# A stream of weights: the rows of two neighbouring loads laid out in turns in HBM, and fourteen single slots at the end

## The edit

The slots of two neighbouring DMAs (four slots, 4 MB) are laid out as one block on the host: the 32 KB of one partition lie together, first the 16 KB of the first DMA, then the 16 KB of the second. Each DMA thus reads 128 rows of 16 KB whose starts are 32 KB apart, with the neighbour's rows in the gaps. The single slots keep their layout. Since the number of paired slots has to be a multiple of four, the tail has fourteen single slots, and 118 DMAs of two slots remain.

```diff
-TAIL = (1,) * 12
+TAIL = (1,) * 14
 IN_FLIGHT = 3
...
                 at = s % RING
-                rows_in = w[s * P:(s + n) * P, :].rearrange("(p q) m -> p q m", q=n)
+                if n == GROUP:
+                    two = s - g % 2 * GROUP
+                    rows_in = w[two * P:(two + 2 * n) * P, :].rearrange("(p h q) m -> h p q m", h=2, q=n)[g % 2]
+                else:
+                    rows_in = w[s * P:(s + n) * P, :].rearrange("(p q) m -> p q m", q=n)
...
-    parts = []
-    for s, n, _ in fetches(len(stream)):
+    parts, single = [], len(stream) - len(TAIL)
+    for s in [*range(0, single, 2 * GROUP), *range(single, len(stream))]:
+        n = 2 * GROUP if s < single else 1
         parts.append(np.stack([shared[name][i] for name, i in stream[s:s + n]], axis=1).reshape(n * P, SLOT))
```

## The computation

```python
h = rms_norm(x, norm_mix_pre)                       # x: 512 x 2048
z = h @ w_in                                        # 2048 x 3328, split among four mixers
y_a, y_b, y_d = ...                                 # mixer (512 x 512) @ its own 512 x 2048 weight
y_c = multiscale_pool(zc, c_w_map, c_scale)
merged = sum(sigmoid(h @ w_gate[i] + b_gate[i]) * y_i for i in range(4))   # w_gate: 4 x 2048 x 2048
x = x + rms_norm(merged @ w_o, norm_mix_post)
gu = rms_norm(x, norm_ffn_pre) @ w_ffn_in           # 2048 x 11264
f = (silu(gu[..., :5632]) * gu[..., 5632:]) @ w_ffn_out   # 5632 x 2048
x = x + rms_norm(f, norm_ffn_post)
```

## Baseline

| what | value |
|---|---|
| time, median of 2 | 806.04 us (805.92 to 806.16) |
| profiled execution: its time, its span | 804.09 us, 802.3 us |
| spans of the eight cores | 798.0 to 802.3 us |
| mean granted TensorE clock, die 0 and die 1 | 0.843 and 0.887 |
| PE busy (slowest core) | 629.1 us, 78% |
| DVE, ACT, POOL busy | 16%, 11%, 0% |
| moved by DMA | 265.65 MB, mean 331 GB/s |
| chain that ended last | DMA 71%, PE 24%, DVE 3%, ACT 1%, issue 1% |

### One profiled run, no edit

How to read it: one execution, slowest core, us unless ns; L and a number is a source line. 1 busy time by engine, 2 the same in 40 slices (tenths; PEclk the granted TensorE clock), 3 DMA queues, 4 the chain that set the end, 5 groups by cost and what they waited for, 6 DMA issues and landing times.

```text
span 802.3 us, 6116 instructions; the slowest of 8 cores (798.0 to 802.3 us)
## 1 busy us (share of the span) xinstructions
PE 629.1 (78%) x2633; PEld 243.6 (30%) x2633; DVE 128.2 (16%) x295; ACT 88.4 (11%) x158; POOL 3.2 (0%) x9
## 2 busy tenths in 40 slices
PE   2999988778888877776797676778788866788777
PEld 2454432222222222222233232323233232323235
DVE  3029420210040013004711000010100000000001
ACT  2001241110110011012120000010100000000011
POOL 1000000000000000000000000000000000000000
PEclk9999997877877899999789997877777799877777
DMA  8999999999999999999999999999999999999995
GB/s 258 332 330 335 335 330 339 334 340 339 337 340 343 340 339 341 345 337 342 336 341 330 340 342 342 336 344 341 339 337 337 343 335 338 343 338 339 307 314 187
DMA packets 20088, 265.65 MB, mean 331 GB/s; under 512 B 2239, under 2 KB 2239, under 8 KB 3165
## 3 DMA queue, kind: packets, MB, share of 16 engines
q1 hardware_dynamic: 19728, 263.73, 97.5%
q10 hardware_dynamic: 333, 1.53, 0.7%
HBM read 264.72 MB, written 0.52 MB: 331 GB/s over the span
## 4 chain that ended last, share of the span: by engine, by line
DMA 71%; PE 24%; DVE 3%; ACT 1%; issue 1%; DVEq 0%; SPq 0%; ACTq 0%
DMA ring<-weights 70%; PE psum L757 7%; PE psum L735 7%; PE psum L744 4%; PE psum L960 3%; DMA x<-x_window 1%; DVE stats L504 1%; PE psum L770 0%; PE psum L912 0%; ACT mixers L336 0%; DVE h_tok L631 0%; DVE ht_region L656 0%; DVE x L660 0%; PE psum L927 0%; PE psum L985 0%
## 5 line engine op out<-in xcount | busy, mean ns | idle before, releaser
L757 PE MATMUL psum<-ring,cmap_region 128*64 128x512 f32 x704 | 198.4, 718 | 58.3 <-DMA ring<-weights 57.3
L757 PE MATMUL psum<-ring,ht_region 128*64 128x512 f32 x576 | 160.5, 673 | 39.2 <-DMA ring<-weights 39.2
L960 PE MATMUL psum<-ring,mixers 128*64 128x256 f32 x704 | 100.5, 451 | 28.7 <-ACT mixers L336 16.6
L757 PEld LDWEIGHTS psum<-ring,cmap_region 128*64 128x64 f32 x704 | 58.7, 160 | 191.7 <-issue 126.3
L757 PEld LDWEIGHTS psum<-ring,ht_region 128*64 128x64 f32 x576 | 48.3, 150 | 139.8 <-issue 70.7
L336 ACT ACTIVATE mixers<-psum 64x512 f32<-64x512 f32 (+3 forms) x66 | 34.7, 529 | 416.5 <-PE psum L757 343.0
L960 PEld LDWEIGHTS psum<-ring,mixers 128*64 128x64 f32 x704 | 59.5, 161 | 66.3 <-ACT mixers L336 20.5
L735 PE MATMUL psum<-ring,ht_region 128*128 128x512 f32 (+1 forms) x160 | 64.9, 567 | 0.8 <-DVE ht_region L537 0.8
L624 DVE TENSOR_TENSOR g_sum<-psum,g_tmp 64x512 f32<-64x512 f32 x16 | 10.9, 683 | 214.6 <-ACT g_tmp L336 214.6
L744 PE MATMUL psum<-ring,mixers 128*64 128x512 f32 x128 | 37.9, 751 | 9.1 <-ACT mixers L336 6.7
L688 DVE TENSOR_TENSOR mixers<-psum,mixers 64x512 f32<-64x512 f32 x11 | 7.5, 682 | 230.7 <-ACT mixers L336 230.7
(11 more groups left out here) (118 smaller groups left out, 179.2 us busy)
## 6 DMA issues: line engine op xcount, KB each, us to landing
ring<-weights SPq DMA_DIRECT2D x119, 2048.0 KB, 38.4
ring<-weights SPq DMA_DIRECT2D x11, 1024.0 KB, 10.0
x<-x_window SPq DMA_DIRECT2D x1, 1024.0 KB, 9.0
cmap_region<-pool_map ACTq DMA_DIRECT2D x1, 1024.0 KB, 15.9
ring<-weights SPq DMA_DIRECT2D x4, 256.0 KB, 7.5
out<-h_tok SPq DMA_DIRECT2D x2, 256.0 KB, 2.1
vecs<-vectors ACTq DMA_DIRECT2D x1, 410.0 KB, 9.2
rows<-spread_rows ACTq DMA_DIRECT2D x1, 60.0 KB, 11.3
```

The source lines that it names most:

```text
L757: last_mm = mm(psum[half, bank, :], lhs[:, k, OWN], slot[:, i * NW:i * NW + NW], start=k == 1 or (k == 0 and bias_row is None), stop=k >= ...
L960: last_mm = mm(psum[half, c, 0:HW], f_t[:, j % 2, i, :], slot[:, at:at + HW], start=j == 0 and i == 0, stop=j == FC - 1 and i == SLOT_KT - 1)
```

## Forecast, written ahead of the run

The prediction took the weight stream, at a full DMA share, to bound the kernel. It summed 806.04 us before, 0 for the row addresses and 0.3 us for the tail to 806.4 us, range 798 to 818, with 0.78 for within 2%.

## Measured

| | before | after |
|---|---|---|
| time, median | 805.51 us (803.61 to 806.2, 13 runs) | 802.95 us (802.0 to 805.21, 14 runs) |
| profiled execution: its time, its span | 804.09, 802.3 us | 802.0, 800.1 us |
| spans of the cores | 798.0 to 802.3 us | 797.5 to 800.1 us |
| q1 share of 16 engines | 97.5% | 97.7% |

A forecast was written before the change was run, and what follows sets the result against it.

The forecast's parts named there:

- The bound: Whole kernel: the weight stream sets the time, its queue holding the 16 DMA engines busy for 97.5% of the span.
- 73 to 74 us of PE: From 400 to 700 us: PE busy 73 to 74 us of 100, so PE has room if rows come faster.
- The failed step: Paired part, 248 MB: only the next row's address moves, from 16 KB to 32 KB away; priced at 0 us.
- The condition of the step: Paired part: the stream's rate holds at about 339 GB/s; each per cent is worth some 7.3 us.
- The tail: Tail, two single slots more: 0.13 us lost for each slot of 1.05 MB, 0.3 us for two.
- PE piece of 5.74 us: End behind the last slots: 5.74 us of PE and what follows, said to stay.
- The strongest way to the other side: Paired stream: HBM serves jumps less well, 339 to 328 GB/s, 24.5 us longer, 831 us; slower by over 2% got 0.14.
- mirror image: Paired stream: requests of many engines spread better, at most a few per cent before PE limits; faster by over 2% got 0.08.

## Review

### Why the prediction was wrong

**The bound was right.** The prediction said that the weight stream sets the time at a full DMA share. After the change the queue still fills 97.7% of the sixteen engines' span. (Its 73 to 74 us of PE in each 100 us from 400 to 700 us leave out the middle stretch: from 500 to 600 us PE was busy for 81.3 us, at a granted clock of 0.76. The room was smaller than said, and the sum doesn't hang on it.) In the experiments the time follows the last landing mark of the last weights: it came at 784.2 to 784.7 us in the three traced kernels with contiguous loads and no gain (794.2 to 794.7 us), and at 779.5 to 781.4 us in the four with wider row distances (788.3 to 791.2 us).

**The failed step: the address of the next row was priced at 0 us.** The prediction said that no byte and no row is removed, only the address of the next row moves from 16 to 32 KB away, and set this term to 0 us if the rate holds. With 0.3 us of loss for the tail it forecast 806.4 us, a little slower than the 806.04 us then known; measured were 802.95 us against 805.51 us. The main cause of these 2.6 us (ratio 0.9974) is the layout, rows of one load 32 KB apart in place of 16 KB: with the layout alone the kernel took 789.76 us beside 794.25 us for the kernel before on the same chip (ratio 0.9946, 0.9932 to 0.9961), and the fourteen single slots alone gave nothing (794.3 us). The neighbour's rows in the gaps are not needed for most of it: with the same 32 KB distance and gaps that nobody reads the kernel took 791.2 us beside 794.27 us (ratio 0.9958, 0.9943 to 0.9973). The condition of the step, that the rate holds, was nearly met: from 20 to 700 us the layout alone streamed at 343.1 GB/s, contiguous loads with fourteen single slots at 342.25 GB/s. A quarter of a per cent of the rate is some 1.9 us, and the rest isn't in the mean rate.

**It took the sixteen engines as one.** The prediction reasoned with a mean rate. Each of the sixteen DMA engines leaves a landing mark for its part of a load, and TensorE waits for the last of them. In the traces on the experiments' chip the first and the last mark of a load of contiguous rows lie 4.2 us apart in the first 200 us and 7.9 us from 400 to 600 us (two other contiguous kernels had 7.5 and 8.9 us there); with two loads in turns 2.9 and 6.5 us (5.8 us in another such kernel), with four 2.8 and 4.7 us. The kernels keep only three loads in flight at the end. With that limit taken out of both layouts, the mean mark of the last slot came 3.1 us earlier in turns of two, and the last mark followed it by 2.4 us in place of 3.9 us; the kernel took 790.41 us in place of 794.67 us. In the first measurement, before and after the change, slot 200 shows both terms, but smaller: the mean mark came 0.7 us earlier and the last mark 1.5 us.

**The tail was priced at 0.3 us of loss, and no loss shows.** Fourteen single slots alone gave 794.3 us beside 794.25 us, which can't tell 0.3 us from nothing (the interval is some 1 us to either side). Twenty-six gave 794.24 us (ratio 1.0003, 0.999 to 1.0015), at most 1.2 us more, where the prediction's 0.13 us a slot would make fourteen further slots cost 1.9 us. That price came from the rate behind 760 us against the middle, but the stretch holds a part of the dip in which the engines are brought together once, however long the tail is. With the limit of three in flight removed the time was the same, 794.67 beside 794.27 us. The prediction also took a PE piece of 5.74 us for work behind the last slots; it starts at 780.3 us, while the last slot lands in the mean at 793.7 us. This changed nothing in the sum, as the end was only said to stay.

**The strongest way to the other side did not come.** It was that HBM would serve each jump less well, at 328 GB/s and 831 us. The small gain goes the way of the prediction's mirror image, requests of the many engines that spread better, which had no term in the sum. Whether the requests do spread better isn't shown.

The Trainium skill, "DMA: Bandwidth & Descriptors", section "Latency and other measured facts", gives slower DMA copies of [128 x 16 KiB] tiles for row pitches of 512 KiB and more, at large powers of two, and calls its explanation, aliasing of HBM channels by the streams of the partitions in lock-step, an inference. No run here goes to such distances. This case's runs agree that the row distance alone changes the time, and show that from 16 to 32 and 64 KB it does not hurt: 794.25, 789.76 and 788.3 us. The Trainium skill, "HBM Reference", section "Specifications (TRN2)", gives about 358 GB/s for each core when both cores of a pair stream; the 338 to 344 GB/s of the traces lie a little below it.

**What stays open.** Why a wider distance evens the packets out isn't shown: the traces have no address and no HBM bank. The mean packet of 16 KB is the same to 0.3 ns before and after the change and with the tail alone and the layout alone; without the limit of three in flight it is 1.6 ns shorter in turns. From all packets of that last pair, the sixteen engines are busy for 771.7 us contiguous (15253 x 765.9 ns + 1676 x 397.1 ns, over 16) and 769.7 us in turns (15253 x 764.3 + 1676 x 391.9), while the last slot lands at 784.7 and 780.1 us: 2.0 us less of busy time and 2.6 us less of engines without work or not yet at work. Open too is why the gain was 0.26% where the kernel before took 805.51 us and 0.54% for the layout alone on the chip where it took 794.25 us. The whole change was not run on the latter, so that the layout is the cause of the 2.6 us is carried over from there.

### What to carry to other kernels

When a stream of large loads sets the time, the layout of the rows over the addresses is worth a try even if no byte and no packet changes: it cost nothing on the device, and here the layouts with 32 or 64 KB between the rows of a load gained 0.3 to 0.7% over rows end to end. Look at the landing marks of the single DMA engines, and not only at GB/s, for the slowest engine sets the landing. Don't expect a different number of smaller loads at the end to pay by itself: price a dip once, not per slot.

### What the runs showed of the hardware

With contiguous loads the sixteen DMA engines of a core drifted 9 to 10 us apart over 740 us of full load. Holding the last loads to three in flight brought them to 2.5 us of each other within four or five loads, and that made no difference in time (ratio without it 1.0004, 0.9991 to 1.0018). Wider row distances lessened the drift on the experiments' chip, to 7 to 8 us at 32 KB and 6 us at 64 KB; in the first measurement it stayed at 9 us at 32 KB. 16 KB packets are very uneven under this load: median 655 ns, mean 764.5 ns, the slowest hundredth from 1484 ns in the contiguous layout. A wider row distance raised the median (676 ns at 32 KB, 705 ns at 64 KB) and cut the slow end (1403, then 1299 ns), so the median packet got slower while the kernel got faster.
